# Foreign key rotation and decay tables in the projection stage, narrow projection blocks and retention gate in later stages

## The chip, the cores and the metric

The kernel runs as one program on the 8 cores of one Trainium2 chip. The cores exchange nothing: six of them take windows of the latent tokens and two take windows of the context tokens, with the same instructions on other data. The metric is the device time of the slowest core, in microseconds (us). The engines are called by the profile's names: PE (matmul), PEld (its weight loads), DVE (vector), ACT (activations), POOL and SP (which issues most DMAs).

## The reference

The kernel computes one trunk layer of a hybrid model. Cut to what matters here:

```
h = rms_norm(x, norm1_g) * (1.0 + sc1) + sh1
rq, rk, rv, rg, wr, wk, wv, dw, da, dg, gate_a, gate_b = split(h @ w_in)
q, k = rope_2d(q, rot), rope_2d(k, rot)
log_gamma = jax.nn.log_sigmoid(ret_decay)
# retention, in both directions, over chunks; R is the state
scores = einsum('bhid,bhjd->bhij', qi, ki) * decay_in
o = einsum('bhij,bhjv->bhiv', scores, vi) + einsum('bhid,bhdv->bhiv', qi, R) * cross_decay
R = R * chunk_decay + einsum('bhjd,bhjv->bhdv', ki * state_decay, vi)
y_a = head_norm(o, ret_gn_w, ret_gn_b) * jax.nn.silu(rg)
# branch B is RWKV-7 on (wr, wk, wv, dw, da, dg); then merge, output projection, PEER experts
```

All inputs are float32.

## The kernel before, in words

The program is a row of stages. Each is a function with its own semaphores and buffers, it describes what every engine does in order, and all engines meet at its end. Nothing of one stage overlaps the next. Each core owns 192 tokens (its own window; `OWN_W` is 194 with the neighbours) and reads 896 more in 14 slots of 64 (the foreign tokens), in `FT` = 7 tiles of 128. The stages that matter, with their time in the trace of core 3:

- `entry_and_wide` (to 205 us): norm, modulation and the wide part of the projection.
- `qkv_projection` (205 to 322): q, k and v of the retention branch, in 6 blocks of 256 columns of the weights. PE makes 40 tiles; each is 24 matmuls (a number split in two, three products for each of 8 rows of the contraction). Tiles use 4 PSUM buffers; ACT copies the even tiles out, DVE the odd ones (L463, L481). Each block of weights is split into its two halves by ACT (L457) and DVE (L472) while PE works on the block before. The first four blocks give the foreign keys and values `fkv` as well as the own ones, the last two only own queries.
- `retention` (322 to 419): its table `order` sets the order of PE and ACT, and the text of the DVE part sets that of DVE. DVE rotates own queries and keys (L706 to L714 with 96 rows), ACT and DVE make the decay tables (`fdec`, `odec`: absolute value, exponential, logarithm, exponential), DVE rotates the foreign keys into `fx` (the same lines with 128 rows), and multiplies them by the decay of each direction into `fk` (`decayed_keys`, L749). There is one `fk` for both directions, so the second direction waits for PE's matmuls of the first. PE does 8 blocks of the narrow projection (L644: 4 of `wr`, 4 of the retention gate `rg`), transposes the rotated own tiles (L654), sums the foreign states (`foreign`, L661), and then runs the heads: `score` (L670), `sum` (L679, L682), and once `last` (L691), the state of the own window. ACT copies narrow blocks out, takes the sigmoid of the gate (L620), and makes the decays of the masks (L614). DVE combines them (`mask_of`, L753 and L754) and multiplies the scores by the mask (L797), which PE waits for.
- `foreign_operands` (419 to 520): for each of 4 pairs of heads ACT and PE make the gates, ACT centres the convolution, squares, and takes the norm, and DVE does the rest. Its `order` spreads the other 17 narrow blocks (L971, two PSUM buffers, copied out by ACT at L936) between these steps: 2 after the first gates, then per pair 1 before `norm` and 3 (at the end 2) after it. Both PE and ACT follow this one order.
- `own_operands` (520 to 568): the same for the own window. ACT takes the sigmoid of the narrow blocks of the other gates there (L1133), between the two directions.
- after 568: the RWKV-7 scan, group norms, merge and the PEER experts, which the change does not touch.

Of the kernel before, what the change touches and what calls it, by code (L numbers as in the profile page):

```python
# [18 lines left out]
ACT = mybir.ActivationFunctionType  # L19
# [41 lines left out]
EARLY = RG + PAIRS  # L61
# [343 lines left out]
def qkv_projection(nc, hh, hl, weights, raw, first, own, fkv):  # L405
# [3 lines left out]
    with ExitStack() as ctx:  # L409
# [3 lines left out]
        ps = [pb(f"qp_ps{u}", [P, QKV_N]) for u in range(NP)]  # L413
        w_hi, w_lo, mm_done, zeroed = (sem("qp_" + x) for x in ("whi", "wlo", "mm", "zeroed"))
# [9 lines left out]
        with nc.Block() as block:  # L424

            @block.sync
            def _(sp):
                for b in range(2, QKV):
                    sp.wait_ge(w_lo, b - 1)
                    sp.dma_start(w, weights[b]).then_inc(in_w, 16)  # L430
# [21 lines left out]
            def _(act):  # L452
# [5 lines left out]

                split(1)
                for n in range(0, len(tiles), 2):  # L460
                    act.wait_ge(mm_done, n + 1)
                    out, x = copy_out(n)
                    nc.scalar.activation(out, x, ACT.Copy).then_inc(copied[0], 1)  # L463
                    for b in range(2, QKV):
                        if n <= last_of[b - 2] < n + 2:
                            split(b)

            @block.vector
            def _(dve):
# [3 lines left out]

                if SLOTS % 2:
                    nc.vector.memset(fkv[CH:P, FT - 1, :], 0.0).then_inc(zeroed, 1)
                split(1)
                for n in range(1, len(tiles) + 1, 2):
                    if n < len(tiles):
                        dve.wait_ge(mm_done, n + 1)
                        out, x = copy_out(n)  # L480
                        nc.vector.tensor_copy(out, x).then_inc(copied[1], 1)  # L481
                    for b in range(2, QKV):
# [4 lines left out]
def retention(nc, d, own, fkv, oT, h_own, narrow, state_out, states_stored, ahead):  # L487
# [8 lines left out]

    order, blocks = [], iter([("narrow", n) for n in range(EARLY)])
    for n, before in enumerate((4, 1, 1, 1)):
        order += [next(blocks) for _ in range(before)] + [("turn", n)]
    order += list(blocks) + [("foreign", 0), ("foreign", 1), ("score", 0)]  # L500
# [3 lines left out]
    with ExitStack() as ctx:  # L504
        sb, pb, sem = opener(nc, ctx)
        lgp, lgr = sb("r_lgp", [P, 2, PAIRS]), sb("r_lgr", [P, 2, H])
        tmp = sb("r_tmp", [P, 4, 16])
        dist = sb("r_dist", [P, 2, FT])
        here = sb("r_here", [P, 2, FT])
# [3 lines left out]
        tail = sb("r_tail", [TM, 2, 2])  # L513
        cos, sin = sb("r_cos", [TM, 2, 2, HD]), sb("r_sin", [TM, 2, 2, HD // 2])
        fcos, fsin = sb("r_fcos", [P, FT, HD]), sb("r_fsin", [P, FT, HD // 2])
        fdec = sb("r_fdec", [P, 2, FT, H])
        odec = sb("r_odec", [TM, 2, 2, H])
# [4 lines left out]
        fx, fk = sb("r_fx", [P, FT, 512]), sb("r_fk", [P, FT, 512])  # L522
# [3 lines left out]
        ft1, ft2 = (flat(fk)[:, q * FT * 256:(q + 1) * FT * 256].rearrange("p (t c) -> p t c", t=FT) for q in range(2))  # L526
        t1, t2 = (flat(fk)[0:TM, q * 1024:(q + 1) * 1024].rearrange("p (t c) -> p t c", t=4) for q in range(2))
        xc = fx[0:TM, 0:4, :]
        ok = flat(fk)[0:TM, 0:2048].rearrange("p (r t c) -> p r t c", r=2, t=2)
        qkT = sb("r_qkT", [P, 2, PAIRS, OWN])  # L530
        qs = qd
# [8 lines left out]
        sig = sb("np_sig", [P, PAIRS, OWN_W])  # L540
        spare = sig[0:TM].rearrange("p j t -> p (j t)")
        both = lambda t: t.rearrange("p (t i) -> p t i", t=2)
        mask = [sb(f"r_mask{u}", [TM, 2, OWN])[:] for u in range(2)] + [both(spare[:, u * 2 * OWN:(u + 1) * 2 * OWN]) for u in range(2)]
        ps = [pb(f"np_ps{u}", [P, OWN_W]) for u in range(2)]
        mm_done, copied, sig_done, silu_s, masked_s = (sem("np_" + x) for x in ("mm", "cp", "sig", "silu", "masked"))
# [4 lines left out]
        (in_c, in_e, in_f, in_l, abs_s, dec_s, lg_s, tab_s, mask_e, mask_u, link_s, fk_s, kvf_s, orot_s, tr_s, tcp_s, ok_s,  # L550
         kvo_s, edge_s, qs_s, sc_s, pm_s, po_s, fin_s, arg_s) = (sem("r_" + n) for n in (
# [2041 lines left out]
```

## Time and profile before

| what | value |
|---|---|
| time, median of 3 runs | 1529.55 us (1523.91 to 1535.9) |
| the profiled execution | 1541.17 us, its span on core 3 1539.4 us |
| spans of the 8 cores | 1496.0 to 1539.4 us |
| PE busy over the span | 1288.7 us (84%) |
| DVE busy | 869.0 us (56%) |
| ACT busy | 286.2 us (19%) |
| mean granted clock of PE | 0.901 to 0.913 |

The profile is one execution, seen on its slowest core. Busy time of PE is pipelined and says which stretch it fills, not how well. The granted clock is the share of full speed that TensorE was given: 1.00 is 2.4 GHz and 0.50 is 1.2 GHz. The columns of a stretch are its start and end, its length, then busy time and instructions of PE, PEld, DVE, ACT and POOL, the granted clock, the DMA share and GB/s. In a timeline the last brackets give how long the engine had been idle and what ended it.

### The profile page before, as it was taken

The numbers are of one execution on the slowest core, as the hardware profiler recorded it, in microseconds if no ns is written. First come the engines' busy times: TensorE is split into PE (matmuls) and PEld (weight loads), VectorE is DVE, ScalarE is ACT, GpSimd is POOL, SyncE is SP. The second block draws the span as 40 slices with busy tenths as digits, with TensorE's granted clock in tenths as the row PEclk, the third lists the DMA queues.
The fourth block names the chain that finished last, engine by engine and source line by source line (L and its number), as shares of the span: only waits on it lengthen the run. The fifth ranks groups of instructions, "written<-read, shape, count | busy, mean of one in ns | idle before, by whom it ended". The sixth has DMA issues, their size and how long they took to land. (4 is left out here: it accounts for less than half of the span.)

```text
span 1539.4 us, 25868 instructions; the slowest of 8 cores (1496.0 to 1539.4 us)
## 1 busy us (share of the span) xinstructions
PE 1288.7 (84%) x10616; PEld 891.6 (58%) x10616; DVE 869.0 (56%) x1865; ACT 286.2 (19%) x548; POOL 512.4 (33%) x520
## 2 busy tenths in 40 slices
PE   6579999968887537888886787999898979898995
PEld 4579999967586526888775786333332323233331
DVE  2576611157389886777735156464656565656441
ACT  4200111123168431222221311010000010000000
POOL 1400000000000431777302023656565646556551
PEclk9599999988689658999998997999999999999998
DMA  9635311031053100000014468999998989999993
GB/s 293 211 121 200 117 56 56 28 112 49 20 207 120 58 1 3 4 4 3 3 60 139 140 182 294 307 295 321 306 306 295 318 288 294 306 322 303 327 318 96
DMA packets 74484, 264.82 MB, mean 172 GB/s; under 512 B 12212, under 2 KB 14836, under 8 KB 70400
## 3 DMA queue, kind: packets, MB, share of 16 engines
q0 software_dynamic: 52832, 200.83, 39.6%
q1 hardware_dynamic: 19840, 62.02, 12.1%
q8 instruction: 84, 1.38, 0.4%
q10 hardware_dynamic: 1696, 0.33, 0.1%
q14 instruction: 32, 0.26, 0.1%
HBM read 261.92 MB, written 1.23 MB: 171 GB/s over the span
## 5 line engine op out<-in xcount | busy, mean ns | idle before, releaser
L2295 DVE SCALAR_TENSOR_TENSOR pe_p<-pe_u,pe_xb 128x1024 f32<-128x1024 f32 (+1 forms) x176 | 214.9, 1221 | 250.9 <-issue 189.0
L2106 PE MATMUL pe_acc<-pe_v,pe_ws 128*32 128x512 f32 (+2 forms) x704 | 343.4, 617 | 2.6 <-DVE pe_summed L2314 2.6
L2009 POOL DMA_INDIRECT pe_u<-in_peer_u,pe_idxT x176 | 174.3, 991 | 232.3 <-DVE pe_p L2295 96.6
L2009 POOL DMA_INDIRECT pe_v<-in_peer_v,pe_idxT x176 | 164.7, 936 | 79.3 <-issue 37.5
L2106 PEld LDWEIGHTS pe_acc<-pe_v,pe_ws 128*32 128x32 f32 (+2 forms) x704 | 63.1, 108 | 188.2 <-issue 187.8
L2075 PE MATMUL pe_xb<-pe_x_hi,pe_one 86*128 86x512 f32 x352 | 161.8, 460 | 6.5 <-DVE pe_p L2295 4.4
L2075 PEld LDWEIGHTS pe_xb<-pe_x_hi,pe_one 86*128 86x128 f32 x352 | 68.6, 195 | 153.8 <-DVE pe_p L2295 77.8
L2076 PE MATMUL pe_xb<-pe_x_lo,pe_one 86*128 86x512 f32 x352 | 143.9, 409 | 0.0
L1051 POOL TENSOR_TENSOR oo_rc<-narrow,op_rw_cols 128x768 f32<-128x768 f32 x1 | 2.2, 2164 | 348.4 <-POOLq L96 348.4
L142 PE MATMUL wp_ps<-h_hi,wp_wh 128*128 128x372 f32 (+1 forms) x216 | 74.8, 346 | 12.4 <-DVE wp_wl L357 6.7
L2076 PEld LDWEIGHTS pe_xb<-pe_x_lo,pe_one 86*128 86x128 f32 x352 | 69.2, 197 | 8.7
L142 PE MATMUL wp_ps<-h_lo,wp_wh 128*128 128x372 f32 (+1 forms) x216 | 73.1, 339 | 0.0
L142 PE MATMUL wp_ps<-h_hi,wp_wl 128*128 128x372 f32 (+1 forms) x216 | 73.1, 338 | 0.0
L2184 ACT ACTIVATE pe_w<-pe_dots 128x8 f32<-128x8 f32 (+1 forms) x24 | 5.0, 209 | 355.6 <-DVE pe_p L2295 191.7
L971 PE MATMUL nf_ps<-h_own,nf_w 128*128 128x194 f32 x272 | 54.8, 363 | 14.2 <-ACT narrow L936 14.2
L971 PEld LDWEIGHTS nf_ps<-h_own,nf_w 128*128 128x128 f32 x272 | 51.6, 214 | 16.9 <-issue 15.5
L2044 PE MATMUL pe_acc<-h,ps_w 128*128 128x172 f32 x256 | 45.6, 336 | 11.9 <-PEq L96 6.9
L1511 POOL TENSOR_TENSOR rw_ct<-rw_gb,rw_c_lev 128x512 f32<-128x512 f32 (+1 forms) x39 | 43.9, 1145 | 33.2 <-PE rw_py L1386 24.6
L132 DVE SCALAR_TENSOR_TENSOR md_acc<-md_w,act_c,md_acc 128x256 f32<-128x256 f32 x133 | 54.0, 480 | 0.0
L2044 PEld LDWEIGHTS pe_acc<-h,ps_w 128*128 128x128 f32 x256 | 43.4, 212 | 13.4 <-issue 9.5
L1386 PE MATMUL rw_py<-rw_tt,rw_ct 64*64 64x64 f32 x960 | 35.9, 224 | 18.2 <-DVE rw_tt L1627 17.3
L142 PEld LDWEIGHTS wp_ps<-h_hi,wp_wh 128*128 128x128 f32 x216 | 41.8, 193 | 14.3 <-DVE wp_wl L357 7.0
(433 smaller groups left out, 2537.1 us busy)
## 6 DMA issues: line engine op xcount, KB each, us to landing
md_w<-in_ada_w POOLq DMA_DIRECT2D x17, 1024.0 KB, 7.9
nf_w<-in_w_narrow SPq DMA_DIRECT2D x17, 512.0 KB, 4.1
ps_w<-in_peer_wq SPq DMA_DIRECT2D x16, 512.0 KB, 6.8
raw<-in_w_qkv SPq DMA_DIRECT2D x6, 1024.0 KB, 4.8
wp_w<-in_w_wide SPq DMA_DIRECT2D x9, 512.0 KB
wide<-in_xT SPq DMA_DIRECT2D x8, 559.0 KB
md_lent<-in_ada_w SPq DMA_DIRECT2D x4, 1024.0 KB
np_w<-in_w_narrow SPq DMA_DIRECT2D x8, 512.0 KB, 4.9
```

The costliest lines, as they stand in the source:

```text
L132: ins = nc.vector.scalar_tensor_tensor(acc, w[:, k, :], c[:, k:k + 1], acc, ALU.mult, ALU.add)
L142: mm = nc.tensor.matmul(out, a, b, start=start and n == 0, stop=stop and n == len(passes) - 1)
L971: mm = MM(ps[m % 2][:], w[m % NW][:, k, :], h_own[:, k, :], start=(k == 0), stop=(k == KD - 1))
L1386: mm = MM(py_[LANES[e], j, :], ct[LANES[e], l, j, :], tt[LANES[e], j, :], start=True, stop=True)
L1511: op = TT(ct[:, k, j, :], gb[g % RING][:, j, 0, :], lev[:, k, r, :].unsqueeze(1).broadcast_to([P, j.stop - j.start, CH]), ALU.mult)
L2009: pool.indirect_dma_start(out=to[0:rows(n)], out_offset=None, in_=table, in_offset=bass.IndirectOffsetOnAxis(ap=idxT[0:rows(n), n:n + 1], ...
L2044: mm = MM(psq[n % 2], w[n % NW][:, k, :], h2[:, k, :], start=(k == 0), stop=(k == KD - 1))
L2075: MM(xb[n % 2][:, at], s, xh[:, t, at], start=True, stop=False)
L2076: mm = MM(xb[n % 2][:, at], s, xl[:, t, at], start=False, stop=True)
L2106: mm = MM(acc[b * BATCH:b * BATCH + size(b), at], wsel[group_of[m] % 2][0:rows(m), i, 0:size(b)], vb[m % NV][0:rows(m), at], start=(k % ST ...
L2184: A(wt[:, at], dots[:, at], ACT.Gelu_apprx_tanh).then_inc(gelu_s, 1)
L2295: V.scalar_tensor_tensor(prod[n % 2][0:r], ub[n % NU][0:r], 1.0, xb[n % 2][0:r], ALU.mult, ALU.mult, accum_out=dots[0:r, n:n + 1]).then_in ...
```

## The change

`qkv_projection` takes over the decay tables: its SP queue loads their seven inputs ahead of the weights, ACT and DVE compute the tables in three steps after the copies of the first three tiles each (`logs`), and DVE rotates one foreign tile of keys in place after each of seven of its copies in blocks 2 and 3 (`turn_keys`). `retention` starts with the decayed keys, has an `fk` for each direction, and its order on PE puts the foreign states first, then four narrow blocks with the transposes between them. The four narrow blocks of the gate go to `foreign_operands` (3 instead of 2, and 4 instead of 3 after each of the first three norms). The gate's sigmoid and product go to `own_operands`: the sigmoid ahead of the other one on ACT, the product as the last work of DVE.

```diff
-EARLY = RG + PAIRS
+EARLY = WR + PAIRS
...
 def qkv_projection(nc, d, decay, hh, hl, weights, raw, first, own, fkv):
...
+                for t, name in ((lgp, "decay_part"), (lgr, "decay_row"), (dist, "c_fdist"), (here, "c_fhere"), (tail, "c_tail")):
+                    sp.dma_start(t[:], d[name]).then_inc(in_d, 16)
+                for t, name in ((fcos, "c_fcos"), (fsin, "c_fsin")):
+                    sp.dma_start(t[:], d[name]).then_inc(in_f, 16)
...
+                    TT(each(turn1), v[:, :, :, 0, :], sine, ALU.mult)
+                    link(TT(each(turn2), v[:, :, :, 1, :], sine, ALU.mult))
+                    link(TT(heads, heads, fcos[:, t, :].unsqueeze(1).broadcast_to([P, H, HD]), ALU.mult))
+                    TT(v[:, :, :, 0, :], v[:, :, :, 0, :], each(turn2), ALU.subtract).then_inc(keys_s, 1)
+                    TT(v[:, :, :, 1, :], v[:, :, :, 1, :], each(turn1), ALU.add).then_inc(keys_s, 1)
...
+                    if n < 6:
+                        logs(n // 2)
+                    t = (n - last_of[1]) // 2 - 1
+                    if 0 <= t < FT:
+                        turn_keys(t)
...
 def retention(nc, d, decay, own, fkv, oT, h_own, narrow, state_out, states_stored, ahead):
...
+    order = [("foreign", 0), ("foreign", 1), ("narrow", 0), ("turn", 0), ("narrow", 1), ("turn", 1), ("narrow", 2), ("turn", 2),
+             ("turn", 3), ("narrow", 3), ("score", 0)]
...
-        fx, fk = sb("r_fx", [P, FT, 512]), sb("r_fk", [P, FT, 512])
+        fk = [sb(f"r_fk{u}", [P, FT, 512]) for u in range(2)]
...
-                        if RG <= n < RG + PAIRS:
-                            A(sig[:, n - RG, :], ps[n % 2][:], ACT.Sigmoid).then_inc(sig_done, 1)
...
+                for r in range(2):
+                    for j in range(PAIRS):
+                        decayed_keys(r, j)
                 dve.wait_ge(in_e, 16 * len(early))
...
 def foreign_operands(nc, d, shared, wide, fx, fv, fg, h_own, narrow, ahead):
...
-    order = [("gates", 0)] + more(2)
+    order = [("gates", 0)] + more(3)
...
-        order += more(1) + [("norm", j)] + more(3 if j < PAIRS - 1 else 2)
+        order += more(1) + [("norm", j)] + more(4 if j < PAIRS - 1 else 2)
...
 def own_operands(nc, shared, wide, narrow, ox, ov, og, bonus, ahead):
...
+                        A(silu[:], narrow[:, RG:RG + PAIRS, :], ACT.Sigmoid).then_inc(open_s, 1)
                         A(narrow[:, DG:NARROW, :], narrow[:, DG:NARROW, :], ACT.Sigmoid).then_inc(open_s, 1)
...
+                dve.wait_ge(open_s, 1)
+                TT(narrow[:, RG:RG + PAIRS, :], narrow[:, RG:RG + PAIRS, :], silu[:], ALU.mult).then_inc(silu_s, 1)
+                dve.wait_ge(silu_s, 1)
```

PE at the start of retention, before (`np_ps` is a narrow block, `r_shared` first the transposes and then the scores, `r_pkv` the foreign states, `r_po` the sum of a head):

```order
L644 MATMUL np_ps<-h_own,np_w 128x194 x32
L654 MATMUL r_shared<-r_ident,r_rot 128x96 x4
L644 MATMUL np_ps<-h_own,np_w 128x194 x8
L654 MATMUL r_shared<-r_ident,r_rot 128x96 x4
L644 MATMUL np_ps<-h_own,np_w 128x194 x8
L654 MATMUL r_shared<-r_ident,r_rot 128x96 x4
L644 MATMUL np_ps<-h_own,np_w 128x194 x8
L654 MATMUL r_shared<-r_ident,r_rot 128x96 x4
L644 MATMUL np_ps<-h_own,np_w 128x194 x8
L661 MATMUL r_pkv<-ret_fkv,r_fk 128x128 x56
L670 MATMUL r_shared<-r_qkT 96x192 x4
L679 MATMUL r_po<-r_pm,ret_own 64x192 x2
```

And with the change, on the same engine at the same place:

```order
L715 MATMUL r_pkv<-ret_fkv,r_fk 128x128 x56
L698 MATMUL np_ps<-h_own,np_w 128x194 x8
L708 MATMUL r_shared<-r_ident,r_rot 128x96 x4
L698 MATMUL np_ps<-h_own,np_w 128x194 x8
L708 MATMUL r_shared<-r_ident,r_rot 128x96 x4
L698 MATMUL np_ps<-h_own,np_w 128x194 x8
L708 MATMUL r_shared<-r_ident,r_rot 128x96 x8
L698 MATMUL np_ps<-h_own,np_w 128x194 x8
L724 MATMUL r_shared<-r_qkT 96x192 x4
L733 MATMUL r_po<-r_pm,ret_own 64x192 x2
```

The foreign states stand first, four narrow blocks are gone, and the last narrow block stands right ahead of the first scores.

ACT in the foreign operands with the change, from the copies after the first norm on (`fo_kc` and `fv` are `centre`, `fo_sw<-fo_kc` is `square`, `fo_sw<-fo_zw` and `fo_a` are the gates):

```order
L962 ACTIVATE narrow<-nf_ps 128x194 x4
L927 ACTIVATE fo_kc<-wide,op_rw_cols 128x896
L928 ACTIVATE fv<-wide,op_rw_cols 128x896
L956 ACTIVATE fo_sw<-fo_kc,op_rw_cols 128x896
L919 ACT_TABLE_LOAD
L919 ACTIVATE fo_sw<-fo_zw,op_rw_fbias 128x64 x14
L919 ACTIVATE fo_a<-fo_za,op_rw_fbias 128x64 x14
L962 ACTIVATE narrow<-nf_ps 128x194
```

Before, the first of these rows read x3: ACT now copies a fourth block before it comes to the next pair's centre and square.

## Rows read from the trace of the kernel before

**Rows 1.** Busy time by stretch (us, instructions), granted clock, DMA share, GB/s, core 3.
```profile
205.00:208.00 3.00, 2.60 (x12) 2.63 (x13) 0.68 (x1) 1.91 (x1) 0.00 (x0) 0.53 0.01 3
205.00:322.00 117.00, 115.56 (x960) 115.36 (x960) 19.75 (x25) 17.03 (x25) 0.00 (x0) 0.99 0.11 37
383.00:410.00 27.00, 26.59 (x83) 17.08 (x84) 9.49 (x15) 2.24 (x4) 0.00 (x0) 0.50 0.00 1
410.00:419.00 9.00, 7.14 (x39) 4.43 (x37) 2.69 (x6) 0.81 (x1) 0.00 (x0) 1.00 0.08 29
419.00:520.00 101.00, 75.73 (x736) 69.65 (x736) 90.19 (x102) 70.64 (x178) 0.00 (x0) 0.86 0.43 144
```

**Rows 2.** Timeline of DVE, projection: start, length, line, [idle before <- releaser].
```profile
287.19 2.28 DVE L472 TENSOR_TENSOR qp_first_l<-raw,qp_first_h 128x2048 fp32r<-128x2048 f32 x1
...
303.94 0.42 DVE L481 COPY ret_fkv<-qp_ps 128x256 f32<-128x256 f32 x1 [5.28 <-PE qp_ps L142]
```

**Rows 3.** Timeline of DVE, first half of retention.
```profile
325.78 0.69 DVE L706 TENSOR_TENSOR r_fx<-ret_own,r_cos 96x512 f32<-96x512 f32 x1 [4.37 <-DMA r_sin<-in_c_sin]
...
338.43 3.88 DVE L706 TENSOR_TENSOR r_fx<-ret_fkv,r_fcos 128x3584 f32<-128x3584 f32 x1
342.23 4.78 DVE L711 TENSOR_TENSOR r_fk<-ret_fkv,r_fsin 128x256 f32<-128x256 f32 x14
347.04 2.03 DVE L713 TENSOR_TENSOR r_fx<-r_fx,r_fk 128x1792 f32<-128x1792 f32 x1
...
351.35 4.10 DVE L749 TENSOR_TENSOR r_fk<-r_fx,r_fdec 128x896 f32<-128x896 f32 x4
364.81 1.09 DVE L749 TENSOR_TENSOR r_fk<-r_fx,r_fdec 128x896 f32<-128x896 f32 x1 [9.36 <-PE r_pkv L661]
```

**Rows 4.** Timeline of PE, retention (x counts two records per matmul).
```profile
351.33 2.83 PE L644 MATMUL np_ps<-h_own,np_w 128*128 128x194 f32 x16
...
362.98 12.67 PE L661 MATMUL r_pkv<-ret_fkv,r_fk 128*128 128x128 f32 x112
...
383.40 1.51 PE L679 MATMUL r_po<-r_pm,ret_own 96*64 96x192 f32 x4 [6.93 <-DVE r_pm L797]
...
386.32 1.59 PE L670 MATMUL r_shared<-r_qkT 64*96 64x192 f32 x4
...
390.78 1.59 PE L670 MATMUL r_shared<-r_qkT 64*96 64x192 f32 x4
...
404.16 6.59 PE L691 MATMUL r_pkv<-ret_own,r_fk 96*128 96x128 f32 x32
...
413.08 0.89 PE L670 MATMUL r_shared<-r_qkT 64*96 64x192 f32 x4
```

**Rows 5.** Timeline of DVE and ACT, retention: gate, masks and decays.
```profile
371.13 0.96 DVE L767 TENSOR_TENSOR narrow<-narrow,np_sig 128x776 f32<-128x776 f32 x1
...
373.21 0.95 DVE L753 TENSOR_TENSOR r_mt<-r_mt,r_diff 96x768 f32<-96x768 f32 x1
374.19 0.55 DVE L754 TENSOR_TENSOR np_sig<-r_mt 96x384 f32<-96x384 f32 x1
...
374.84 1.12 ACT L614 ACTIVATE r_mt<-r_diff,r_lgr 96x384 f32<-96x384 f32 x2 [3.41 <-DVE np_sig L754]
```

**Rows 6.** Timeline of PE, ACT and DVE, foreign operands.
```profile
454.12 4.55 PE L971 MATMUL nf_ps<-h_own,nf_w 128*128 128x194 f32 x16 [3.17 <-ACT narrow L936]
...
500.40 8.03 PE L971 MATMUL nf_ps<-h_own,nf_w 128*128 128x194 f32 x32 [3.87 <-ACT narrow L936]
...
461.94 1.04 ACT L930 ACTIVATE fo_sw<-fo_kc,op_rw_cols 128x896 f32<-128x896 f32 x1 [1.04 <-DVE fo_u L1015]
...
452.10 1.09 DVE L1031 TENSOR_TENSOR fx<-fx,fo_sw 128x896 f32<-128x896 f32 x1 [1.18 <-ACT fo_sw L912]
...
475.24 1.09 DVE L1031 TENSOR_TENSOR fx<-fx,fo_sw 128x896 f32<-128x896 f32 x1 [0.22 <-ACT fo_sw L912]
```

**Rows 7.** Timeline of DVE, end of the own operands.
```profile
563.71 0.96 DVE L1191 TENSOR_TENSOR ox<-oo_kk,oo_cum 128x768 f32<-128x768 f32 x1 [0.23 <-ACT oo_cum L1129]
```

More of the change, by code:

```diff
@@ L413, in qkv_projection @@
         ps = [pb(f"qp_ps{u}", [P, QKV_N]) for u in range(NP)]
+        lgp, lgr, dist, here, tmp, fdec, tail, odec = decay.values()
+        fcos, fsin = sb("qp_fcos", [P, FT, HD]), sb("qp_fsin", [P, FT, HD // 2])
+        turn1, turn2 = (sb(f"qp_turn{u}", [P, QKV_N]) for u in range(2))
+        in_d, in_f, abs_s, one_s, log_s, arg_s, exp_s, dec_s, link_s, linka_s, keys_s = (
+            sem("qp_" + x) for x in ("in_d", "in_f", "abs", "one", "log", "arg", "exp", "dec", "link", "linka", "keys"))
         w_hi, w_lo, mm_done, zeroed = (sem("qp_" + x) for x in ("whi", "wlo", "mm", "zeroed"))
@@ L484, in _, with retention @@
                             split(b)
-def retention(nc, d, own, fkv, oT, h_own, narrow, state_out, states_stored, ahead):
+def retention(nc, d, decay, own, fkv, oT, h_own, narrow, state_out, states_stored, ahead):
     NW = 3
     LAST_AT = 4
[L497 to L500, printed above, removed]
+    order = [("foreign", 0), ("foreign", 1), ("narrow", 0), ("turn", 0), ("narrow", 1), ("turn", 1), ("narrow", 2), ("turn", 2),
+             ("turn", 3), ("narrow", 3), ("score", 0)]
     for h in range(H):
@@ L505, in retention @@
         sb, pb, sem = opener(nc, ctx)
[L506 to L509, printed above, removed]
+        lgp, lgr, fdec, odec = (decay[n] for n in ("lgp", "lgr", "fdec", "odec"))
         steps = sb("r_steps", [P, 2])
@@ L627, in _ @@
                     if step == "foreign":
-                        decays(2 * n)
-                        decays(2 * n + 1)
+                        decays(n)
+                    if step == "score" and n == 0:
+                        decays(2)
+                        decays(3)
                     if step == "score" and n >= 4:
@@ L2406, in program @@
                 foreign = operand_constants(right(operands), FOREIGN_CONSTANTS)
-                retention(nc, d, own, fkv, oT, h_own, narrow, out["ret"], states_stored, load(foreign) + load(shared))
+                retention(nc, d, decay, own, fkv, oT, h_own, narrow, out["ret"], states_stored, load(foreign) + load(shared))
                 tokens.close()
```

205 lines of the change are left out of this document (104 added, 101 removed).

## The prediction

> **What bounds the kernel now.** I read the busy time by stretch first, to see which engine fills the stages that the change touches; then the timelines of PE, DVE and ACT there, where the brackets say which wait ends last.
>
> In the projection PE fills 115.56 of 117 us at a clock of 0.99 [rows 1]: it is the bound. DVE has 19.75 us of work, and idles 5.28 us between two of its copies [rows 2].
>
> Retention has two parts. Up to 383.4 us nothing is bound by one engine. DVE works first on own rotations, after 4.37 us of waiting for their DMA, then on the foreign keys from 338.43 on; the decayed keys of the second direction start only at 364.81, after 9.36 us of idling on PE [rows 3], because PE had four narrow blocks ahead of the foreign states, which begin at 362.98 [rows 4]. PE then idles 6.93 us until DVE's first masked score [rows 4]. The second part is PE's alone: from one score to the next 4.46 us (386.32 to 390.78) [rows 4], at a granted clock of 0.50 from 383 to 410, although PE is busy for 26.59 of those 27 us; only from 410 on the clock is 1.00 [rows 1].
>
> In the foreign operands DVE is busy for 90.19 of 101 us and PE for 75.73 [rows 1], yet DVE's step after a norm waits for ACT: 1.18 us at the first pair and 0.22 us at the second [rows 6]. ACT in turn waits only 1.04 us there for DVE [rows 6]. So ACT and DVE are level, and whatever delays ACT by more than about a microsecond per pair delays the stage. In the own operands DVE waits 0.23 us for ACT and ends the stage [rows 7].
>
> **Projection: 0 us.** DVE gets the foreign rotation: 3.88 + 4.78 + 2 x 2.03 = 12.7 us for 7 tiles [rows 3], 1.8 us each, some 2.3 with a tile's own waits. The busiest interval then holds a copy of 0.42, a rotation and a split of 2.28 [rows 2]: 5.0 us, while its copies come every 0.42 + 5.28 = 5.7 us. Four PSUM buffers let PE run on for two further tiles. The tables are a dozen small operations and two table loads on ACT, under 6 us over three tile pairs, and seven DMAs stand ahead of a weight load that waits for DVE's first split anyway. Bounds: 0, and if a rotation missed its interval each time, 7 x 2.3 = 16 us. I take 0, because the slack is read from the same rows. If that cover goes, PE stalls.
>
> **Retention up to the first sum: -28 us.** DVE no longer waits for anything at the start. It began at 325.78 after 4.37 us of waiting, so it was free at 321.4; I take 322.2. A decayed key takes 4.10 / 4 = 1.03 us in a row, 1.1 alone [rows 3], so PE starts at 323.3. The foreign states are 12.67 us for all eight groups at full clock, 1.58 each [rows 4], more than DVE's 1.03: PE sets the pace. A stage has just begun there; in the first 3 us of the projection, at the same kind of place, the clock was 0.53 [rows 1]; I add 1.7 us. PE ends them at 337.7. Own rotations follow the keys on DVE: 8 x 1.03 for the keys and four own tiles at 1.8 to 2.3 us (8.3 in all), so 338.7, beside PE's first narrow block. Then PE has a narrow block with its transposes three times, 2.83 and 0.2 us more, so 3.0 each [rows 4], one more transpose of 0.4 and the last block: 349.8. ACT copies that block (0.3) and only then makes the decays of masks 2 and 3, 1.12 us for the first [rows 5]; DVE makes the masks, 2 x (0.95 + 0.55) [rows 5], and the masked score (0.6). The first sum starts at 349.8 + 0.3 + 1.12 + 3.0 + 0.6 + 0.3 for semaphores = 355.2, instead of 383.4: -28.2 us. DVE's own work is done earlier: from 364.81 to its first masked score, 0.6 before 383.4, lie 18.0 us that hold all that is left to it after the rotations, and four keys and the gate that go (4.4 and 0.96), so 12.6 remain, 338.7 + 12.6 = 351.3 [rows 3, 4, 5]. That end of the range, if PE's and ACT's chain did not hold, is -31.5. The other: DVE starts at 325.8 (+3.6) and the foreign states run at half clock to their end (12.7 - 1.7 = 11.0 more): -13.6. I take the chain, since each link has its own row.
>
> **The eight heads: 0 us.** PE ends the two first scores at 350.7 and idles for 4.5 us. Before it idled 6.93. The nearest row to 4.5 is the idle of 3.17 us in the foreign operands, after which a narrow block took 4.55 instead of 2.83 us [rows 6, 4]: half the clock. So the heads start at 0.50 again, and before, they did not get out of it by their own work until `last`, 6.59 us of 128-row matmuls, had run [rows 1, 4]. The other end is full clock throughout: see the first rival.
>
> **Foreign operands: +8.7 us.** Four narrow blocks more, 11.3 us of PE at full clock. The first stands ahead of the second gates and delays the ACT chain to the first norm, for which DVE already waits [rows 6]: +2.8. The next three stand after a norm. ACT copies two blocks only once its norm is done, so PE starts the third after 3.17 us of idling and at half clock (4.55), and the fourth comes behind it: two in a row took 8.03 us [rows 6], 3.5 for the second, and 2.8 if the clock is back. ACT reaches the next square later by that less its 1.04 us of slack: +1.8 to +2.5, I take +2.1, twice; after the third norm there is no centre and no gates, +1.7. Sum 2.8 + 4.2 + 1.7 = 8.7. Bounds: 7, and 4 x (4.55 + 0.33) = 19.5 if each block runs at half clock and nothing of it is covered. SP's queue is passed by four more weight loads, which stand three blocks ahead of PE; the third one at the start stands behind the gates' weights in the queue and delays nothing.
>
> **Own operands: +1.9 us.** The gate's sigmoid on 776 elements stands ahead of what DVE waits for; ACT's nearest row is 1.12 us for 768 elements [rows 5], less nothing, since DVE already waits 0.23 [rows 7]: +0.9, and +0.96 [rows 5] for the product at the end, behind all else. The 0.96 that goes from retention is inside the -28.
>
> Sum: -28.2 + 8.7 + 1.9 = -17.6 us. The profiled execution took 1541.17 us, its span 1539.4; it would take 1523.6. It is 11.6 us above the median of the runs, 1529.55, so the median becomes **1512.0 us**, 1.15% less.
>
> **Rivals.**
>
> *A, the heads at full clock.* After 410 score and sum ran at 1.00, and a score took 0.89 instead of 1.59 us [rows 4]. If the idle of 4.5 us does not cost the clock, five heads take 0.56 of 20.8 us and `last` 3.6 instead of 6.6: -12.2 us more, so 1500. For it: the pause is shorter than the 6.93 before. Against it: 3.17 sufficed elsewhere [rows 6]. The Trainium skill, "TensorE: Matmul & The Clock Gate", Part 1 on the clock gate, says that "the default state is throttled, and activity releases the throttle"; by that the heads, which keep PE busy all through, should have got the full clock back within them and would do so again. The trace does not agree: 26.59 us busy of 27 at 0.50 [rows 1]. Chance 0.10.
>
> *B, the moved blocks cost their full length at half clock.* Foreign +19.5 instead of +8.7: -6.8, 1523. For it: the clock drops after each pause there. Against it: a block right after another got faster. Chance 0.20, with all mixtures that end above 1515.
>
> *C, slower.* A rotation between DVE's copies runs over 5.7 us together with them, PE waits for a free buffer in the projection, and each such pause takes its clock to half, as at 205 [rows 1]. The point is 3.3 us more for a rotation than I have. Fourteen tiles at half clock cost 14 x 2.85 x 0.8 = 32 us: +14, 1544. Against it: 5.28 us of idle before each copy [rows 2]. Chance 0.04.
>
> *D, the work moved, the time did not:* the early stages shorten, but the slowest core's last part, which differs by tens of microseconds between cores, takes it back. Nothing in the program waits for a fixed time. It gives about 1526. Chance 0.06.
>
> My forecast gets 0.60; its own spread of some 5 us (and that of a median) crosses -1%. About 1%, 15.3 us, is what a measurement of this kernel can tell from no change. Faster by more: about 0.8 of 0.60 plus A, 0.58. Slower: 0.04. Within: 0.38. The range leaves out most of C and the end of A and takes in B: **1498 to 1525**.
>
> **What would show each step.** The projection keeps 115.6 us of PE busy at 0.99, no idle of PE. The foreign states begin within 2 us of retention's start and the first sum 32 to 35 us after it. PE idles 4 to 5 us before the first sum, and scores stay 4.46 us apart. The foreign operands last 108 to 111 us and DVE waits there 3 us at the first norm; the own operands 50. Wrong if scores are 2.5 us apart (A), if PE is interrupted in the projection (C), or if the foreign stage passes 115 us (B).

## The result, and the profile of the changed kernel

The changed kernel takes 1507.4 us (median of 4 runs, 1505.1 to 1514.1) beside 1529.8 for the kernel before. The ratio of its time to that of the kernel before is 0.988, 95% interval 0.985 to 0.992, so it is 12 to 24 us faster. The forecast was 1512.0. A second series, shown with the experiments, gave 0.993 (0.987 to 0.998), 3 to 19 us faster. Executions in which the cores of one die ran at a lower clock are left out of all ratios.

What comes behind the stages that were changed differs between executions by some 8 us in the mean of the cores, and by more from core to core. From the start of the RWKV scan to the end of a core's span the kernel before takes 947.1 us in the mean, the changed one 953.9 and 953.2 in its two series, and the other kernels below, which run the same instructions there, 945.6 to 952.8 (without that with `LAST_AT = 7`). So I read the gain from the stages ahead of the scan. The table gives stage lengths in us as the mean over the eight cores of one profiled execution, from the timelines of PE and DVE of each core. The columns are retention up to the first sum (from the projection's last matmul), the heads (first to last sum), the foreign operands and the own operands (first DVE instruction of the stage to that of the next one), and all from the projection's first matmul to DVE's first instruction of the scan. The experiments' rows belong to the sections behind.

| kernel | up to first sum | heads | foreign | own | start to scan |
|---|---|---|---|---|---|
| before | 61.7 | 33.3 | 101.6 | 47.5 | 361.9 |
| changed | 33.2 | 33.2 | 108.6 | 49.2 | 341.7 |
| changed, second series | 33.6 | 32.9 | 108.5 | 49.2 | 341.8 |
| rotation only | 44.1 | 33.3 | 102.2 | 49.2 | 347.4 |
| blocks only | 56.2 | 33.3 | 108.1 | 49.2 | 364.4 |
| filled pause | 34.5 | 21.1 | 108.4 | 49.2 | 330.5 |
| own states first | 33.7 | 18.9 | 107.7 | 49.1 | 327.2 |
| copies in the norm | 33.3 | 33.1 | 107.3 | 49.2 | 340.4 |
| one block to the end | 33.3 | 33.2 | 105.9 | 49.2 | 339.2 |
| three steps | 33.5 | 17.3 | 106.6 | 49.2 | 324.6 |
| three steps, corrected | 33.6 | 17.3 | 102.3 | 49.2 | 320.2 |

From before to changed: -28.5, 0, +7.0, +1.7, in all some -20 us. The mean span of the eight cores fell by 13.3 us between the two profiled executions (1512.6 to 1499.3), so 6.9 us of these 20 do not show in it; that is no more than what the part behind the scan's start varies by. Rows of the changed kernel are of core 3, the core of [rows 1 to 7], unless a sentence says otherwise. Busy time by stretch (us, instructions), granted clock, DMA share, GB/s; they answer to [rows 1]:

```profile
205.50:322.00 116.50, 115.58 (x960) 115.36 (x960) 35.79 (x69) 20.82 (x35) 0.00 (x0) 0.99 0.12 40
320.00:350.00 30.00, 26.83 (x210) 25.73 (x208) 26.20 (x42) 9.39 (x25) 0.00 (x0) 1.00 0.40 122
355.00:382.00 27.00, 27.00 (x91) 17.32 (x90) 8.21 (x14) 2.24 (x4) 0.00 (x0) 0.54 0.00 1
390.00:499.50 109.50, 85.72 (x800) 80.12 (x800) 90.18 (x102) 72.00 (x183) 0.00 (x0) 0.87 0.46 152
```

DVE has 16 us more work in the projection, and PE is as busy as before, 115.58 us at 0.99. Timeline of DVE: the one interval that holds a rotation and a split of weights, the end of another rotated tile and the copy behind it, the decayed keys, the masks of head 2, and the first masked score:

```profile
289.72 2.29 DVE L510 TENSOR_TENSOR qp_first_l<-raw,qp_first_h 128x2048 fp32r<-128x2048 f32 x1
292.70 0.42 DVE L562 COPY ret_fkv<-qp_ps 128x256 f32<-128x256 f32 x1 [0.69 <-PE qp_ps L142]
...
300.64 0.42 DVE L552 TENSOR_TENSOR ret_fkv<-ret_fkv,qp_turn 128x256 f32<-128x256 f32 x1
304.13 0.42 DVE L562 COPY ret_fkv<-qp_ps 128x256 f32<-128x256 f32 x1 [3.07 <-PE qp_ps L142]
...
322.38 8.11 DVE L759 TENSOR_TENSOR r_fk<-ret_fkv,r_fdec 128x896 f32<-128x896 f32 x8 [0.83 <-PEq L96]
...
350.20 0.95 DVE L789 TENSOR_TENSOR r_mt<-r_mt,r_diff 96x768 f32<-96x768 f32 x1 [1.41 <-ACT r_mt L668]
...
353.32 0.55 DVE L823 TENSOR_TENSOR r_pm<-r_shared,r_mask 96x384 f32<-96x384 f32 x1
```

After a rotation DVE still idles 3.07 us (5.28 before [rows 2]), but behind the rotation and the split together only 0.69 us is left: that is the margin of this move on DVE. The keys start 0.83 us into the stage, and the wait that delays the masks is now for ACT's decays. Timeline of PE, retention; it answers to [rows 4]:

```profile
323.52 12.77 PE L715 MATMUL r_pkv<-ret_fkv,r_fk 128*128 128x128 f32 x112 [2.44 <-DVE r_fk L759]
336.13 2.80 PE L698 MATMUL np_ps<-h_own,np_w 128*128 128x194 f32 x16
339.30 0.52 PE L708 MATMUL r_shared<-r_ident,r_rot 96*128 96x96 f32 x4 [0.36 <-DVEq L785]
...
345.97 2.83 PE L698 MATMUL np_ps<-h_own,np_w 128*128 128x194 f32 x16
348.73 0.90 PE L724 MATMUL r_shared<-r_qkT 64*96 64x192 f32 x8
354.02 1.51 PE L733 MATMUL r_po<-r_pm,ret_own 96*64 96x192 f32 x4 [4.39 <-DVE r_pm L823]
...
356.93 1.59 PE L724 MATMUL r_shared<-r_qkT 64*96 64x192 f32 x4
...
361.39 1.59 PE L724 MATMUL r_shared<-r_qkT 64*96 64x192 f32 x4
...
374.77 6.28 PE L745 MATMUL r_pkv<-ret_own,r_fk 96*128 96x128 f32 x32
380.98 0.89 PE L724 MATMUL r_shared<-r_qkT 64*96 64x192 f32 x4
```

The foreign states run at full clock from their first matmul, on all eight cores of this execution. PE idles 4.39 us before the first sum, and scores are again 4.46 us apart (356.93 to 361.39), until `last` has run. Timeline of DVE in the foreign operands, the step behind each of the four norms, and in the own operands (to compare with [rows 6, 7]):

```profile
427.14 1.09 DVE L1057 TENSOR_TENSOR fx<-fx,fo_sw 128x896 f32<-128x896 f32 x1 [3.35 <-ACT fo_sw L938]
...
450.25 1.09 DVE L1057 TENSOR_TENSOR fx<-fx,fo_sw 128x896 f32<-128x896 f32 x1 [0.19 <-ACT fo_sw L938]
...
476.18 1.09 DVE L1057 TENSOR_TENSOR fx<-fx,fo_sw 128x896 f32<-128x896 f32 x1 [3.01 <-ACT fo_sw L938]
...
493.23 1.09 DVE L1057 TENSOR_TENSOR fx<-fx,fo_sw 128x896 f32<-128x896 f32 x1 [4.45 <-ACT fo_sw L938]
...
543.03 0.96 DVE L1219 TENSOR_TENSOR ox<-oo_kk,oo_cum 128x768 f32<-128x768 f32 x1 [0.96 <-ACT oo_cum L1156]
```

DVE waits 3.35 us for ACT at the first norm instead of 1.18, and one pair on this core takes 25.9 us instead of 23.1. Which pair does so differs by core. PE on core 3, two narrow blocks behind the first norm:

```profile
429.16 5.51 PE L997 MATMUL nf_ps<-h_own,nf_w 128*128 128x194 f32 x32 [3.15 <-ACT narrow L962]
```

The same place on core 4:

```profile
429.17 8.30 PE L997 MATMUL nf_ps<-h_own,nf_w 128*128 128x194 f32 x32 [3.15 <-ACT narrow L962]
```

The pause is the same 3.15 us; on one core the clock stays full, on the other it halves.

### The profile page after: what moved, and what is told of

The parts are those of the page before. It is cut to its first block and busy times, and to the rows that moved or that the text cites. A ratio compares the mean times of both kernels' runs of the same rounds, so it can differ in the third digit from the quotient of the medians.

```text
span 1512.0 us, 25885 instructions; the slowest of 8 cores (1482.6 to 1512.0 us)
## 1 busy us (share of the span) xinstructions
PE 1294.7 (86%) x10616; PEld 893.3 (59%) x10616; DVE 872.2 (58%) x1883; ACT 283.3 (19%) x543; POOL 511.9 (34%) x520
## 3 DMA queue, kind: packets, MB, share of 16 engines
q1 hardware_dynamic: 20528, 62.05, 12.1%
## 5 line engine op out<-in xcount | busy, mean ns | idle before, releaser
L2137 PE MATMUL pe_acc<-pe_v,pe_ws 128*32 128x512 f32 (+2 forms) x704 | 349.6, 626 | 7.4 <-DMA pe_v<-in_peer_v,pe_idxT 4.8
L142 PE MATMUL wp_ps<-h_hi,wp_wh 128*128 128x372 f32 (+1 forms) x216 | 75.1, 348 | 12.2 <-DVE wp_wl L357 6.8
L997 PE MATMUL nf_ps<-h_own,nf_w 128*128 128x194 f32 x336 | 66.7, 361 | 11.8 <-ACT narrow L962 11.8
L997 PEld LDWEIGHTS nf_ps<-h_own,nf_w 128*128 128x128 f32 x336 | 63.7, 213 | 14.5 <-issue 13.2
L1542 POOL TENSOR_TENSOR rw_ct<-rw_gb,rw_c_lev 128x512 f32<-128x512 f32 (+1 forms) x39 | 43.8, 1144 | 33.2 <-PE rw_py L1417 25.9
L1417 PE MATMUL rw_py<-rw_tt,rw_ct 64*64 64x64 f32 x960 | 35.8, 224 | 18.1 <-DVE rw_tt L1658 17.3
```

Source lines behind the costliest of these rows:

```text
L142: mm = nc.tensor.matmul(out, a, b, start=start and n == 0, stop=stop and n == len(passes) - 1)
L997: mm = MM(ps[m % 2][:], w[m % NW][:, k, :], h_own[:, k, :], start=(k == 0), stop=(k == KD - 1))
L1417: mm = MM(py_[LANES[e], j, :], ct[LANES[e], l, j, :], tt[LANES[e], j, :], start=True, stop=True)
L1542: op = TT(ct[:, k, j, :], gb[g % RING][:, j, 0, :], lev[:, k, r, :].unsqueeze(1).broadcast_to([P, j.stop - j.start, CH]), ALU.mult)
L2137: mm = MM(acc[b * BATCH:b * BATCH + size(b), at], wsel[group_of[m] % 2][0:rows(m), i, 0:size(b)], vb[m % NV][0:rows(m), at], start=(k % ST ...
```

## The experiments

### Which part gives the gain: rotation only, and blocks only

Rotation only leaves the four gate blocks in retention:

```diff
-EARLY = WR + PAIRS
+EARLY = RG + PAIRS
...
-             ("turn", 3), ("narrow", 3), ("score", 0)]
+             ("turn", 3)] + [("narrow", n) for n in range(3, EARLY)] + [("score", 0)]
...
-    order = [("gates", 0)] + more(3)
+    order = [("gates", 0)] + more(2)
...
-        order += more(1) + [("norm", j)] + more(4 if j < PAIRS - 1 else 2)
+        order += more(1) + [("norm", j)] + more(3 if j < PAIRS - 1 else 2)
```

> The changed kernel, but the four narrow blocks of the retention gate stay in the retention stage, behind the last transpose; only the decay tables and the foreign rotation are moved (and the gate's product, which stays at the end of the own operands). Theory (the parts add up): the four blocks cost their 11.3 us of PE at full clock in retention, nothing hides them, so the first sum comes at 365.6 us instead of 354.3 and PE's pause before it stays 4 to 4.5 us; in return the foreign operands take 101.6 us again instead of 108.6. Against the changed kernel +4.3 us, against the kernel before -14 to -18 us, a ratio near 0.991. Rival 1 (DVE's masks would have been the limit of retention anyway): the blocks fill the pause and most of what DVE needs, the first sum comes less than 8 us later than 354.3 and the kernel is as fast as the changed one or faster. Rival 2 (the foreign operands did not grow because of the blocks): they stay at 108 us and the kernel is 11 us slower than the changed one.

Measured: ratio 0.992 (0.988 to 0.997). The first sum comes 10.9 us later than in the changed kernel, the foreign operands take 102.2 us. Timeline of PE:

```profile
343.95 13.36 PE L698 MATMUL np_ps<-h_own,np_w 128*128 128x194 f32 x80
357.24 0.90 PE L724 MATMUL r_shared<-r_qkT 64*96 64x192 f32 x8
362.53 1.39 PE L733 MATMUL r_po<-r_pm,ret_own 96*64 96x192 f32 x4 [4.39 <-DVE r_pm L823]
```

Five blocks stand in a row where one stood, and the pause behind them is as long as before. The theory holds and both rivals fall: by the stages this kernel reaches the scan 5.7 us behind the changed one (347.4 and 341.7), where 4.3 was expected and rival 2 had 11. Blocks only makes the other half of the change, and the gate's sigmoid and product move as there:

```diff
-EARLY = RG + PAIRS
+EARLY = WR + PAIRS
...
-    for n, before in enumerate((4, 1, 1, 1)):
+    for n, before in enumerate((1, 1, 1, 1)):
...
-    order = [("gates", 0)] + more(2)
+    order = [("gates", 0)] + more(3)
...
```

> The kernel before, with the four narrow blocks of the retention gate, its sigmoid and its product moved out of retention as in the change; the decay tables and the foreign rotation stay at the start of retention. Theory: retention is shorter by the blocks' PE time alone, 10 to 11.5 us (the foreign states start near 351.5 instead of 363.0 and the first sum near 372.5 instead of 383.4), the foreign operands are 7 us longer and the own ones 1.7: in all -1 to -3 us, a ratio of 0.998 to 1.000. So nearly all of the change's gain would come from the tables and the rotation. Rival: with the blocks gone DVE's rotation and tables alone set the start of the foreign states (DVE's first decayed key came at about 351.4 in the kernel before as well), or DVE's own chain up to the masks sets the first sum; then retention gains less than 8 us and the kernel is 1 to 5 us slower than before. Second rival: the two parts need each other the other way round, and the blocks alone give over 8 us.

Measured: ratio 1.002 (0.998 to 1.007). Retention gains 5.5 us, not 10 to 11.5, the foreign operands cost 6.5, the own ones 1.7: +2.7 us to the scan. My theory was wrong, and the first rival right (less than 8 us in retention, the kernel 1 to 5 us slower by the stages; the ratio alone shows no difference). Timeline of DVE:

```profile
339.78 3.88 DVE L704 TENSOR_TENSOR r_fx<-ret_fkv,r_fcos 128x3584 f32<-128x3584 f32 x1
...
352.69 4.09 DVE L747 TENSOR_TENSOR r_fk<-r_fx,r_fdec 128x896 f32<-128x896 f32 x4
```

Timeline of PE:

```profile
353.84 15.58 PE L659 MATMUL r_pkv<-ret_fkv,r_fk 128*128 128x128 f32 x112 [3.41 <-DVE r_fk L747]
...
374.83 1.51 PE L677 MATMUL r_po<-r_pm,ret_own 96*64 96x192 f32 x4 [4.58 <-DVE r_pm L792]
```

PE waits 3.41 us for the first decayed key, which the rotation holds until 352.69 (351.35 in [rows 3]), and then runs the foreign states in 15.58 us instead of 12.67, at a mean granted clock of 0.81 from 353.5 to 370 us. In the mean of the cores the foreign states start 35.4 us behind the projection instead of 41.0, 5.6 us earlier; what their lower clock costs is about what the shorter pause before the first sum (4.58 instead of 6.93 us here) gives back. So in the kernel before half of the four blocks' time was hidden beside DVE's rotation. Moved alone, they lose; behind the rotation's move they give 10.9 us for 6.4 in the foreign operands. The rotation and tables by themselves are worth 17.6 us of retention, and are the part that has to come first.

### What sets the clock of the heads

Filled pause puts two useless products of a narrow block's size into PE's pause:

```diff
-        order += [("score", h + 1)] * (h + 1 < H) + [("sum", h)] + [("last", 0)] * (h == LAST_AT)
+        order += [("score", h + 1)] * (h + 1 < H) + [("fill", 0)] * (h == 0) + [("sum", h)] + [("last", 0)] * (h == LAST_AT)
...
+                    if step == "fill":
+                        pe.wait_ge(copied, 3)
+                        for _ in range(2):
+                            for k in range(KD):
+                                MM(ps[0][:], w[0][:, k, :], h_own[:, k, :], start=(k == 0), stop=(k == KD - 1))
```

> The changed kernel, with two useless products of a narrow block's size (12 matmuls, into a buffer that nobody reads afterwards) in PE's pause before the first sum; nothing else is moved, and no work is left out. Theory (the pause alone costs the clock): the products take 5.7 us from about 350.5 to 356.2, so the first sum is 1 to 2 us later, but the heads run at 1.00: a score takes 0.89 us instead of 1.59, scores are about 2.6 us apart instead of 4.46, the step of the own states 3.6 instead of 6.3 us, and the last sum ends 8 to 11 us earlier than at 387.1. The kernel is 8 to 11 us faster than the changed one. Rival (the clock of the heads is low because of the form of their own matmuls, not because of the pause): the clock falls to 0.50 within the heads all the same, scores go back to 4.46 us apart, and the kernel is 1 to 2 us slower than the changed one.

Measured: the heads take 21.1 us instead of 33.2 on all eight cores, the first sum is 1.3 us later; two runs took 1493.3 and 1502.9 us, too few for a ratio. (The text expected says 12 matmuls; the two products are 16, KD being 8.) Timeline of PE:

```profile
349.67 5.54 PE L743 MATMUL np_ps<-h_own,np_w 128*128 128x194 f32 x32
355.14 0.86 PE L733 MATMUL r_po<-r_pm,ret_own 96*64 96x192 f32 x4
...
356.72 0.89 PE L724 MATMUL r_shared<-r_qkT 64*96 64x192 f32 x4
...
359.12 0.89 PE L724 MATMUL r_shared<-r_qkT 64*96 64x192 f32 x4
```

Without the pause the same scores and sums run at full clock, 2.40 us apart. So the heads do not lose the clock; the pause before them does. What fills the pause here, and in the runs below, are 128-row matmuls; whether lighter ones would hold the clock as well was not tried. Whether they regain it is the next run, with `LAST_AT = 7` instead of 4.

> The changed kernel, with the step of the own states behind the sum of head 7 instead of that of head 4. Theory (the 128-row matmuls of that step bring the full clock back, the heads' own never do): heads 5 to 7 stay at 0.50 too, scores stay 4.46 us apart to the end, the last sum ends 6 us later than at 387.1, and the kernel is 4 to 6 us slower than the changed one. Rival (the clock comes back with time, some 27 us after the pause, whatever PE does): the clock is full from about 385 us on in the heads themselves, score 7 takes 0.89 us, and the time is that of the changed kernel within 2 us.

Measured, on cores 0 to 3 (mean granted clock 0.893 to 0.908; it was 0.840 to 0.848 on the other four, so no total is compared). Window and then timeline of PE, core 3:

```profile
355.00:382.00 27.00, 27.00 (x75) 14.72 (x74) 6.87 (x11) 1.12 (x2) 0.00 (x0) 0.50 0.00 1
```

```profile
376.79 1.59 PE L724 MATMUL r_shared<-r_qkT 64*96 64x192 f32 x4
...
384.19 5.86 PE L745 MATMUL r_pkv<-ret_own,r_fk 96*128 96x128 f32 x32
```

The heads stay at 0.50 to the last with PE busy for 27.00 of 27 us (on core 3), and on these cores the next stage starts 7 to 8 us later behind the projection than in the changed kernel. The rival of a recovery by time, some 27 us after the pause, falls. The Trainium skill, "TensorE: Matmul & The Clock Gate", Part 1, says that activity releases the throttle; 27 us of these busy matmuls did not release it here, while in the changed kernel it was gone behind `last` (a score took 0.89 us at 380.98). The measurement decides.

Own states first needs no useless work:

```diff
-        order += [("score", h + 1)] * (h + 1 < H) + [("sum", h)] + [("last", 0)] * (h == LAST_AT)
+        order += [("score", h + 1)] * (h + 1 < H) + [("last", 0)] * (h == 0) + [("sum", h)]
```

> The changed kernel with one step of PE moved: the states of the own rows, which stood behind the sum of head 4, stand ahead of the sum of head 0, in the pause in which PE waits for the first masked score. Theory (the clock falls in that pause and the scores and sums, which keep PE busy all through, do not get it back; the 128-row work does): PE does 3.6 to 4.5 us of this work where it idled 4.39 us, the clock is 0.9 or more from 355 us on, a score takes 0.89 us and scores are at most 2.7 us apart; the last sum ends 13 to 16 us earlier than at 387.1, the kernel is 12 to 15 us faster than the changed one, a ratio of about 0.978 to the kernel before. Rival 1 (the heads run at 0.50 whatever stands ahead of them): scores stay 4.46 us apart, and only the 4 to 6 us of the step itself, now in the pause, are gained. Rival 2 (at full clock DVE's and ACT's masks become the limit: a mask is two of DVE's operations, 1.5 us, with the masked score 2.1 us, and ACT's decay 1.1 us): scores come 2.5 to 3 us apart with short waits of PE for DVE, and the gain is 9 to 12 us.

Measured: ratio 0.976 (0.969 to 0.983); the scan starts 14.5 us earlier than in the changed kernel. The heads take 17.3 us on seven cores, with scores 2.40 apart: rivals 1 and 2 fall on these. On core 4 they take 30 us. PE on core 4:

```profile
350.56 3.84 PE L745 MATMUL r_pkv<-ret_own,r_fk 96*128 96x128 f32 x32
355.02 0.84 PE L733 MATMUL r_po<-r_pm,ret_own 96*64 96x192 f32 x4 [0.62 <-DVE r_pm L823]
...
356.58 0.89 PE L724 MATMUL r_shared<-r_qkT 64*96 64x192 f32 x4
...
360.19 1.59 PE L724 MATMUL r_shared<-r_qkT 64*96 64x192 f32 x4
```

A pause of 0.62 us is left on every core, and on this one the clock fell within 3 us behind it and stayed down (1.00 from 350 to 356 us, 0.50 from 358 on). Why on one core of eight stays open, and so does whether this pause was the cause.

### Where the foreign operands' 7 us come from

In the mean of all cores, the time to the first norm's step grew from 32.7 to 35.8 us, the three pairs from 23.1, 23.1 and 16.4 to 24.1, 25.4 and 17.0, and the end stayed at 6.3. Copies in the norm lets ACT serve PE's two pending blocks in the middle of each norm:

```diff
...
                     A(sq[u][:], sq[u][:], ACT.Exp, scale=-0.5).then_inc(norm_s, 1)
+                    for _ in range(2):
+                        copy(taken[0])
+                        taken[0] += 1
...
```

> The changed kernel, but in the foreign operands ACT copies the two pending narrow blocks in the middle of a norm, right behind the exponential that DVE waits for, and not behind the whole norm; no other instruction is moved. Theory (the growth of the foreign operands is PE's pause behind each norm, after which the next blocks run at half clock on some cores, and not the blocks' own time): the pauses of 3.15 and 3.87 us behind the norms shrink to less than 1.5 us, two blocks in a row take 5.5 us on every core (8.3 to 8.5 us where they are slow now), DVE's second and third waits for ACT (up to 3.0 us) go to 0.2 us, and the foreign operands take 102 to 104 us instead of 108.6; the kernel is 4 to 7 us faster than the changed one. The first wait of DVE, 3.35 us, stays, as it is from the blocks ahead of the second gates. Rival 1 (ACT itself is full): the two copies, 0.6 us per pair ahead of the exponentials that DVE waits for next, delay DVE by as much, the stage stays at 107 us or more. Rival 2 (DVE's own work sets the pace once the pauses are gone): the pairs take 23.1 us, as two of them do now, and only 3 us are gained.

Measured: ratio 0.991 (0.986 to 0.996), foreign operands 107.3 us. Timeline of DVE:

```profile
425.23 1.09 DVE L1066 TENSOR_TENSOR fx<-fx,fo_sw 128x896 f32<-128x896 f32 x1 [3.38 <-ACT fo_sw L945]
...
448.37 1.09 DVE L1066 TENSOR_TENSOR fx<-fx,fo_sw 128x896 f32<-128x896 f32 x1 [0.23 <-ACT fo_sw L945]
...
471.50 1.09 DVE L1066 TENSOR_TENSOR fx<-fx,fo_sw 128x896 f32<-128x896 f32 x1 [0.22 <-ACT fo_sw L945]
...
487.77 1.09 DVE L1066 TENSOR_TENSOR fx<-fx,fo_sw 128x896 f32<-128x896 f32 x1 [3.68 <-ACT fo_sw L945]
...
491.73 1.09 DVE L1069 TENSOR_TENSOR fx<-fx,fo_u 128x896 f32<-128x896 f32 x1 [1.75 <-ACT fo_cum L952]
```

The first two pairs are back at 23.13 us on every core, the pace of DVE, as rival 2 had it; but the stage gains only 1.3 us of the 5 to 7 expected, and its 107.3 us is also the number of rival 1. PE's pauses did not shrink below 1.5 us as I expected (they are 1.4 to 2.5 us, and some blocks still run at half clock), but no longer reach DVE. In the last norm the copies stand ahead of an exponential that DVE waits for, 1.75 us, and the mean end grew from 6.3 to 8.5 us: most of what the pairs gave is lost there, by rival 1's mechanism. The other term is the head. One block to the end:

```diff
-    order = [("gates", 0)] + more(3)
+    order = [("gates", 0)] + more(2)
...
-        order += more(1) + [("norm", j)] + more(4 if j < PAIRS - 1 else 2)
+        order += more(1) + [("norm", j)] + more(4 if j < PAIRS - 1 else 3)
```

> The changed kernel, with one of its narrow blocks taken from the head of the foreign operands, where three stand between the first and the second gates, and put behind the last norm, where three stand now instead of two. Theory (the third block at the head delays the gates, and so ACT up to the first norm, for which DVE waits 3.35 us): DVE's wait for ACT at its first norm goes to 0.5 to 1.5 us, and the time from the stage's start to that norm goes back from 34.4 to 37.1 us to what it was in the kernel before, 32.0 to 34.6; the third block at the end is beside DVE's last work and costs 0 to 1 us. The foreign operands take 105.5 to 107 us instead of 108.6, the kernel is 2 to 3 us faster than the changed one. Rival (the first part is longer for another reason, as ACT's centre or a DMA): the first norm stays at 34.4 to 37.1 us behind the stage's start, and the stage gets longer by the 2.8 us of the block at its end.

Measured: ratio 0.985 (0.981 to 0.990). Mean head 33.0 us, the end 6.4, the stage 105.9: one block between the gates costs 2.8 us, the same block at the end 0.1. Timeline of DVE, core 4:

```profile
392.76 0.06 DVE L1005 MEMSET fo_eps<- 128x1 f32 x1 [3.16 <-PEq L96]
...
425.04 1.09 DVE L1057 TENSOR_TENSOR fx<-fx,fo_sw 128x896 f32<-128x896 f32 x1 [1.52 <-ACT fo_sw L938]
```

### The findings together

Three steps puts three changes of order into the changed kernel:

```diff
-             ("turn", 3), ("narrow", 3), ("score", 0)]
+             ("turn", 3), ("score", 0)]
...
-        order += [("score", h + 1)] * (h + 1 < H) + [("sum", h)] + [("last", 0)] * (h == LAST_AT)
+        order += [("score", h + 1)] * (h + 1 < H) + [("narrow", 3), ("last", 0)] * (h == 0) + [("sum", h)]
```

and the copies in every norm:

> The changed kernel with three steps put in another order: the states of the own rows ahead of the first sum, the fourth narrow block of retention ahead of them and behind the scores of heads 0 and 1, and ACT's two copies in the middle of each norm of the foreign operands. Theory: PE has 2.8 + 3.8 us of work where it paused 4.39 us, so no core sees a pause before the first sum (one of eight still lost the clock after a pause of 0.62 us, when the states alone stood there) and all eight keep the full clock: scores 2.4 us apart, the last sum 16 us earlier than in the changed kernel on every core; ACT makes the decays of masks 2 and 3 3 us earlier. With 5 to 6 us from the norms the sum is 20 to 22 us less than the changed kernel, a ratio of 0.973 to 0.976 to the kernel before. Rival 1: the masks' chain through ACT and DVE is the limit now, the first sum does not move and PE pauses for DVE among the heads; 16 us less. Rival 2: shorter early stages put the last stage's cores further apart, and the time is that of the run with the own states first.

Measured: ratio 0.979 (0.971 to 0.986). Busy time by stretch, PE first:

```profile
350.00:367.50 17.50, 17.50 (x92) 10.92 (x90) 11.07 (x20) 2.24 (x4) 0.00 (x0) 1.00 0.00 1
```

No pause and full clock in the heads on all eight cores, the scan 17.1 us earlier than in the changed kernel instead of 20 to 22: the copies gave 2.0 us in the foreign operands and not 5 to 6, for the reason seen above. The ratio is not better than with the own states first (the intervals overlap widely); so the total cannot rank these two, and the stages do, by 2.6 us. Three steps, corrected, leaves the last norm's copies behind it and puts one block at the end:

> The run with the three steps in another order, with two corrections: in the last norm ACT copies behind the norm as in the changed kernel, since its copies ahead of the last exponential made DVE wait for it 1.75 us, and one narrow block stands at the end of the foreign operands instead of at their head. Theory (the three pairs are DVE's at 23.1 us each, the head and the tail are ACT's): retention as in that run, 50.8 us from the projection's end to the last sum; the foreign operands 103 to 105 us instead of 106.6; 2 to 4 us less than that run. Rival: at the tail the third block is late, as it starts only after ACT's norm, and at half clock: DVE is done and the stage waits for PE, 106 us or more, and nothing is gained.

Measured: ratio 0.971 (0.963 to 0.979), the lowest of all, though its interval overlaps the two before; foreign operands 102.3 us, within 1 us of the kernel before although they hold four blocks more. Timeline of DVE:

```profile
409.80 1.09 DVE L1066 TENSOR_TENSOR fx<-fx,fo_sw 128x896 f32<-128x896 f32 x1 [2.13 <-ACT fo_sw L945]
...
432.92 1.09 DVE L1066 TENSOR_TENSOR fx<-fx,fo_sw 128x896 f32<-128x896 f32 x1 [0.20 <-ACT fo_sw L945]
...
456.02 1.09 DVE L1066 TENSOR_TENSOR fx<-fx,fo_sw 128x896 f32<-128x896 f32 x1 [0.20 <-ACT fo_sw L945]
```

The changed kernel once more, beside these two:

> The changed kernel itself once more, for its own spread and to stand beside the two others: the same marks as in its first profile (first sum 30.5 us behind the first foreign state, scores 4.46 us apart, foreign operands near 106.7 or near 110 us by core) and a ratio of 0.985 to 0.992 to the kernel before. If the heads run at full clock in this execution, the theory of the pause is wrong or is a matter of chance.

Measured: ratio 0.993 (0.987 to 0.998). Every one of its eight cores pauses 4.38 or 4.39 us before the first sum and runs scores at 1.59 us. In the foreign operands the cores lie between 106.5 and 110.8 us, and the core that is slow is not always the same. One thing differs from the first execution. Timeline of PE, core 0:

```profile
320.45 14.40 PE L715 MATMUL r_pkv<-ret_fkv,r_fk 128*128 128x128 f32 x112 [2.44 <-DVE r_fk L759]
```

On cores 0, 4 and 5 the foreign states take 14.40 us instead of 12.77 after the same pause of 2.44 us (the granted clock of their first 3 us was 0.72 to 0.75, and 1.00 on the other five), and the first sum comes 1.1 us later there.

## Why the prediction was right

By the ratio the time fell by 1.2% where 1.15% was forecast, and 1507.4 lies in the range. So close a match is in part luck: the second series gave 0.7% for the same kernel, and the stages ahead of the scan 20 us, of which totals show 11 to 18. The steps are what was tested:

- **Projection, 0.** Right: 115.58 us of PE at 0.99, with 16.0 us more on DVE. The idle time of [rows 2] was the cover. It was thinner than rival C has it: the 3.3 us hold for an interval without a split, and with the split (5.0 of 5.7 us foreseen) 0.69 us was left.
- **Retention, -28.2.** Measured -28.5 in the mean, -29.4 on core 3 (383.40 to 354.02). Decayed key at 322.38 (322.2 foreseen), foreign states at 323.52 (323.3). The term of 1.7 us for a slow start did not come in this execution: from 320 to 350 us the clock was 1.00. It is a matter of the core and the execution, and not a wrong cost: in the second series three cores of eight paid it, 1.6 us. The length of the pause does not tell the two apart, 2.44 us here and 2.30 us ahead of the half clock at the projection's start [rows 1]. Where it did not come, only part of it was gained, as the first transpose then waited 0.36 us for DVE's own rotations. The chain behind the last block was as drawn, pause of 4.39 us included (4.5 foreseen). What the step did not see is that of the blocks' 11 us half had been hidden beside the rotation. The total did not need it, as both parts were moved at once.
- **The heads, 0.** Right, and now shown by runs: the pause costs the clock, the heads do not regain it. The row of 3.17 us was not the nearest: in retention of the kernel before, on core 3, PE idled 4.25 us ahead of two narrow blocks that then took 8.28 us instead of some 5.5. Rival A priced the full clock at -12.2; with the pause filled the heads measured -12.1.
- **Foreign operands, +8.7.** Measured +7.0. The head, +2.8, measured +3.1. Two full pairs, +2.1 each, measured +1.0 and +2.3: a pair costs 0, 1.5 or 2.7 us, as the two blocks behind PE's pause take 5.5, 7.2 or 8.4 us, and one figure for each was too smooth. The mis-sized term is the last, +1.7 behind the third norm: it measured +0.6. Rival B's half clock at every block did not come.
- **Own operands, +1.9.** Measured +1.7: DVE waits 0.96 instead of 0.23 us for ACT, +0.7, and has the gate's product at its end. (The working says 1.12 us "less nothing" and enters 0.9.)
- **Rivals C and D.** PE was not interrupted in the projection. D's 1526 us lies outside the first series' interval, and at the edge of the second's. That the later part took back some of the gain is not ruled out: from the scan on, both executions of the changed kernel took 6 to 7 us more than the one of the kernel before, within the 8 us by which the same instructions vary here.

The sum was -17.6 and the stages measured -19.8: 1.7 of the 2.2 us between them is the foreign operands, the rest retention and the own operands.

## What to carry to other kernels

Ask of each piece of moved work what hides it now: four blocks beside a rotation of another engine were worth 5.5 us, and 10.9 once the rotation had gone, so moves are to be costed in the order in which they are made. A short pause of PE is to be priced by what runs behind it: here 4.4 us of idling cost 12 us more in the heads, and work that was needed anyway, put into it, took both away. And when an engine gets more work in the gaps of another, the narrowest gap decides: here it had 0.69 us left, where most had 3. A block that delays a chain through two engines at a stage's head cost its full 2.8 us, and 0.1 us at the stage's end.

## What was not expected of the hardware

- After the same pause of 2.44 us the foreign states took 12.77 us on 13 cores of the changed kernel's two profiled executions and 14.40 us on three; ahead of the projection, after 2.30 us, the clock of the first 3 us was 1.00 on one core of the kernel before and 0.50 to 0.65 on seven.
- After equal pauses of 3.15 us PE's clock stayed full on one core and halved on another, in the same execution (5.51 and 8.30 us for the same two blocks); a pause of 0.62 us was followed by half clock on one core of eight, while PE without a pause kept the full clock on all cores in the three runs that had none before the first sum.
- Scores and sums with PE busy for 27.00 of 27 us stayed at 0.50, and the same instructions ran at 1.00 when the clock was full at their start.
